# Last two channel blocks of a gated merge in token order, with the first norm's subtiles between their steps

## The edit

Channel blocks 0 to 5 run as before. Blocks 6 and 7 are done together: for each token block first channel block 6, then 7, and the four `ln1_mix(0, sub)` steps and `ln1_h(0, sub)` stand between them. Behind the merge there remain the four transposes and `ln1_mix(1, 0)` and `ln1_mix(1, 1)`, with the third transpose ahead of the first mix and the fourth ahead of the second. The gate weights get four buffers (A for block 0, B for odd blocks, C for even ones, D for block 7). C and D lie where the second up buffer was, so that buffer's first load is issued behind the merge instead of ahead of it. `mergedT` is tracked by token block for channel blocks 6 and 7. The arithmetic is the same.

```diff
             def load_wg(k, b):
-                dma("pool", wgs[b][0], wg_d.rearrange("(a c) p k n -> c p a k n", a=2)[k], writes=wgs[b][1])
+                w_ = wg_of(k)
+                dma("pool", w_[0], wg_d.rearrange("(a c) p k n -> c p a k n", a=2)[k], writes=w_[1])
+
+            def wg_of(k):
+                return wgs[0 if k == 0 else 3 if k == 7 else 1 if k % 2 else 2]
...
-            wup, wup_r = place(s, "wup", BF16, [2, 8, 512], 102400, nres=2)
+            wups = [place(s, "wupA", BF16, [8, 512], 102400)]
...
-            wup_ring.need(0)
+            wup_ring.load(0, 0)
+            wup_ring.nxt = 1
             wgs.append(place(s, "wgB", BF16, [2, 8, 128], 36864, nres=2))
+            wgs.append(place(s, "wgC", BF16, [2, 8, 128], 110592, nres=2))
+            wgs.append(place(s, "wgD", BF16, [2, 8, 128], 114688, nres=2))
...
-            for dc in range(8):
+            for dc in range(6):
                 wg_ring.need(dc)
...
-                if dc == 7:
+                if dc == 1:
                     mem.free("wgA")
-                    Rs.append(place(s, "R0", F32, [4, D], 135168, nres=4))
+                if dc == 5:
+                    wg_ring.need(6)
...
                 for tq in range(4):
...
-                    if dc == 7 and tq >= 1:
-                        ln1_mix(0, tq - 1)
-                        if tq >= 2:
-                            ln1_h(0, tq - 2)
+                    merge_block(dc, tq)
+            Rs.append(place(s, "R0", F32, [4, D], 135168, nres=4))
+            emit_scratch_casts(2)
+            for tq in range(4):
+                merge_block(6, tq)
+                if tq > 0:
+                    ln1_mix(0, tq - 1 if tq < 3 else 3)
+                if tq == 2:
+                    ln1_h(0, 0)
+                    ln1_mix(0, 2)
+                if tq == 3:
+                    ln1_h(0, 2)
+                merge_block(7, tq)
+                if tq == 2:
+                    ln1_h(0, 1)
+            ln1_h(0, 3)
+            mem.free("wgC", "wgD")
+            wups.append(place(s, "wupB", BF16, [8, 512], 110592))
+            wup_ring.need(0)
...
-            ln1_mix(0, 3)
             wdn_ring.need(0)
-            ln1_h(0, 2)
-            ln1_h(0, 3)
             ln1_tr(0, 0)
             ln1_tr(0, 1)
+            ln1_tr(0, 2)
             ln1_mix(1, 0)
-            ln1_tr(0, 2)
+            ln1_tr(0, 3)
             ln1_mix(1, 1)
-            ln1_tr(0, 3)
             load_vecb()
```

More of the change, by code:

```diff
@@ L923, in run_seq @@
                 finish_debug(reft, reft_r)
-            mergedT, mergedT_r = place(s, "mergedT", BF16, [8, S], 167936, nres=11)
+            mergedT, mergedT_r = place(s, "mergedT", BF16, [8, S], 167936, nres=14)
             wout, wout_r = place(s, "wout", BF16, [8, D], 151552)
-            wup, wup_r = place(s, "wup", BF16, [2, 8, 512], 102400, nres=2)
+            wups = [place(s, "wupA", BF16, [8, 512], 102400)]
             dma("sp", wout, wout_s, reads=wout_sr, writes=wout_r)
-            wup_ring = Ring(32, 2, lambda k, b: dma("sp", wup[:, b], wup_s[k % 8], reads=[wup_sr[k % 8]],
-                                                    writes=[wup_r[b]]))
-            wup_ring.need(0)
+            wup_ring = Ring(32, 2, lambda k, b: dma("sp", wups[b][0], wup_s[k % 8], reads=[wup_sr[k % 8]],
+                                                    writes=wups[b][1]))
+            wup_ring.load(0, 0)
+            wup_ring.nxt = 1
             wgs.append(place(s, "wgB", BF16, [2, 8, 128], 36864, nres=2))
+            wgs.append(place(s, "wgC", BF16, [2, 8, 128], 110592, nres=2))
+            wgs.append(place(s, "wgD", BF16, [2, 8, 128], 114688, nres=2))
             gts, gts_r = place(s, "gts", BF16, [2, 2, 512], 40960, nres=4)
@@ L984, in ln1_mix @@
                         mm(bk[:, :], mergedT[:, dc, tok], wout[:, dc, hs], dc == 0, dc == 7,
-                           mergedT_r[0:7] + [mergedT_r[7 + tq]] + wout_r, [br])
+                           mergedT_r[0:6] + [mergedT_r[6 + tq], mergedT_r[10 + tq]] + wout_r, [br])
                     kb.op("dve", (lambda bk, hs: lambda e: e.scalar_tensor_tensor(
@@ L1053, in ln2_norm, with gates @@
                     out_d[s, tok, :], R[:, :], Rr))
-            for dc in range(8):
+            def gates(dc, tq):
+                wgt, wgt_r = wg_of(dc)
+                cs = slice(tq * 512, (tq + 1) * 512)
+                gbuf = (dc * 4 + tq) % 2
+                for af in range(2):
+                    bk, br = next_bank()
+                    for kc in range(8):
+                        mm(bk[:, :], wgt[:, af, kc, :], xT[:, kc, cs], kc == 0, kc == 7,
+                           xr_of(tq) + [wgt_r[af]], [br])
+                    kb.op("act", (lambda bk, gbuf, af: lambda e: e.activation(
+                        out=gts[:, gbuf, af, :], in_=bk[:, :], func=AF.Sigmoid))(bk, gbuf, af),
+                        [br], [gts_r[gbuf * 2 + af]])
+                    bfree(br)
@@ new lines, in merge_block @@
+            def merge_block(dc, tq):
+                cs = slice(tq * 512, (tq + 1) * 512)
+                gbuf = (dc * 4 + tq) % 2
+                if dc > 0 or tq not in (1, 2):
+                    gates(dc, tq)
+                if dc == 0 and tq == 0:
+                    gates(0, 1)
+                bka, bra = next_bank()
+                for hp in range(4):
+                    mm(bka[:, :], wao[:, hp, dc * 128:(dc + 1) * 128], attnT[:, hp, cs], hp == 0, hp == 3,
+                       attnT_r[0:3] + [attnT_r[3 + tq]] + wao_r, [bra])
+                kb.op("dve", (lambda bka, gbuf: lambda e: e.tensor_tensor(
+                    out=t12[:, 0, :], in0=bka[:, :], in1=gts[:, gbuf, 0, :], op=ALU.mult))(bka, gbuf),
+                    [bra, gts_r[gbuf * 2]], [t12_r[0]])
+                bfree(bra)
+                if dc == 0 and tq == 1:
+                    gates(0, 2)
+                bkf, brf = next_bank()
+                for gq in range(4):
+                    mm(bkf[:, :], wfo[:, gq, dc * 128:(dc + 1) * 128], reft[:, gq, cs], gq == 0, gq == 3,
+                       reft_r[0::2] * (tq in (0, 3)) + reft_r[1::2] * (tq > 0) + wfo_r, [brf])
+                kb.op("dve", (lambda bkf, gbuf: lambda e: e.tensor_tensor(
+                    out=t12[:, 1, :], in0=bkf[:, :], in1=gts[:, gbuf, 1, :], op=ALU.mult))(bkf, gbuf),
+                    [brf, gts_r[gbuf * 2 + 1]], [t12_r[1]])
+                bfree(brf)
+                kb.op("dve", (lambda gbuf, dc, cs: lambda e: e.tensor_tensor(
+                    out=mergedT[:, dc, cs], in0=t12[:, 0, :], in1=t12[:, 1, :], op=ALU.add))(gbuf, dc, cs),
+                    [t12_r[0], t12_r[1]], [mergedT_r[dc if dc < 6 else 4 * dc - 18 + tq]])
@@ L1056, in run_seq @@
+            for dc in range(6):
                 wg_ring.need(dc)
-                emit_scratch_casts(1)
-                wgt, wgt_r = wgs[dc % 2]
-                if dc == 7:
+                if dc == 1:
                     mem.free("wgA")
-                    Rs.append(place(s, "R0", F32, [4, D], 135168, nres=4))
[L1062 to L1073, removed]
@@ L1075, in run_seq @@
-                for tq in range(4):
[L1076 to L1102, removed]
-                    if dc == 7 and tq >= 1:
-                        ln1_mix(0, tq - 1)
-                        if tq >= 2:
-                            ln1_h(0, tq - 2)
@@ new lines, in run_seq @@
+                if dc == 5:
+                    wg_ring.need(6)
+                if True:
+                    emit_scratch_casts(1)
+                for tq in range(4):
+                    merge_block(dc, tq)
[13 more added lines that the diff above has]
+                    ln1_h(0, 1)
@@ L1135, in up_fg @@
                     for dc in range(8):
-                        mm(bk[:, :], wup[:, ub, dc, j * 128:(j + 1) * 128], h1T[:, dc, :], dc == 0, dc == 7,
-                           h1T_r + [wup_r[ub]], [br])
+                        mm(bk[:, :], wups[ub][0][:, dc, j * 128:(j + 1) * 128], h1T[:, dc, :], dc == 0, dc == 7,
+                           h1T_r + wups[ub][1], [br])
                     rb = fc % 2
@@ L1263, in run_seq @@
                 stores.pop(0)()
-            mem.free("R0", "R1", "wup", "h1T", "vecb", "wdn", "hidT", "rr")
+            mem.free("R0", "R1", "wupA", "wupB", "h1T", "vecb", "wdn", "hidT", "rr")
     try:
```

## The program it belongs to

```python
def _token_mixing(x, ...):
    proj = einsum('bsd,de->bse', x, w_in)
    q, k, v, u_f = ...                      # 24 heads of 64; Fourier input of 512
    gate_a = sigmoid(proj[..., GA_OFF:GF_OFF])
    gate_f = sigmoid(proj[..., GF_OFF:IN_WIDTH])
    ...                                     # dilated window attention in three groups -> attn (512)
    y_attn = einsum('bse,ed->bsd', attn, w_attn_out)
    y_four = einsum('bse,ed->bsd', _fourier_mix(u_f), w_fourier_out)
    merged = gate_a * y_attn + gate_f * y_four
    return einsum('bsd,de->bse', merged, w_out)

mix = _token_mixing(h, ...)
h = _layer_norm(ALPHA * h + mix, ln1_g, ln1_b)
ff = square(relu(h @ w_up + b_up)) @ w_down + b_down
h = _layer_norm(ALPHA * h + ff, ln2_g, ln2_b)
# batch 16, sequence 2048, model width 1024, hidden width 4096, depth 1
```

## Where the time went without the edit

| | |
|---|---|
| time, median of 3 runs | 2208.69 us (2206.17 to 2210.0) |
| profiled execution, its own time | 2208.95 us |
| span of its slowest core (core 1) | 2207.4 us |
| spans of the 8 cores | 2188.7 to 2207.4 us |
| TensorE busy | 2084.6 us (94%) |
| VectorE busy | 1085.7 us (49%) |
| ScalarE busy | 694.0 us (31%) |
| mean granted TensorE clock, core 1 | 0.983 |
| chain that ended last, by engine | PE 85%; DMA 7%; DVE 4%; issue 2%; ACT 1% |

### Its profile

One profiled execution on the slowest core, in us unless ns is written; L12 is line 12 of the kernel. 1 busy time (PEld: TensorE's weight loads), 2 busy tenths in 40 slices (PEclk: granted clock), 3 DMA queues, 4 the chain that ended last, 5 costly groups with the idle time before them and its releaser, 6 DMA issues.

```text
span 2207.4 us, 39530 instructions; the slowest of 8 cores (2188.7 to 2207.4 us)
## 1 busy us (share of the span) xinstructions
PE 2084.6 (94%) x10866; PEld 990.6 (45%) x10866; DVE 1085.7 (49%) x1704; ACT 694.0 (31%) x1182; POOL 178.7 (8%) x234
## 2 busy tenths in 40 slices
PE   6999996899989999999999999989999999999997
PEld 2454443344444444444444544454444444444443
DVE  1235666434474555555232266675347535554543
ACT  1446543222232231413114465542221413132130
POOL 1000000000000010202020000000000002020011
PEclk9999998899999999999999999999999999999999
DMA  9428576574144454538731133246113345354352
GB/s 147 67 43 128 81 102 135 84 166 86 22 168 146 143 185 150 201 115 224 191 111 30 20 56 54 48 112 173 29 20 115 134 159 183 136 182 172 126 199 96
DMA packets 61500, 261.56 MB, mean 118 GB/s; under 512 B 8066, under 2 KB 19346, under 8 KB 41116
## 3 DMA queue, kind: packets, MB, share of 16 engines
q1 hardware_dynamic: 34116, 194.54, 26.1%
q0 software_dynamic: 27168, 64.49, 19.4%
HBM read 306.43 MB, written 35.91 MB: 155 GB/s over the span
## 4 chain that ended last, share of the span: by engine, by line
PE 85%; DMA 7%; DVE 4%; issue 2%; ACT 1%; POOL 0%; DVEq 0%; POOLq 0%; SPq 0%; ACTq 0%
PE bank L329 79%; PE bank L327 5%; DMA pool<-wup_s 3%; DMA pool<-den_s 1%; DMA pool<-xt 1%; DMA pool<-pool 1%; DMA pool<-wdn_s 1%; ACT pool L318 1%; PE bank L1017 1%; DVE pool L755 1%; DVE pool L1199 1%; DVE pool L561 0%; DVE pool L955 0%; DVE pool L1037 0%; DVE pool L1000 0%
## 5 line engine op out<-in xcount | busy, mean ns | idle before, releaser
L329 PE MATMUL bank<-pool 128*128 128x512 bf16 (+1 forms) x8892 | 1979.6, 379 | 55.3 <-DMA pool<-xt 20.7
L329 PEld LDWEIGHTS bank<-pool 128*128 128x128 bf16 x8892 | 870.3, 100 | 1052.3 <-issue 141.2
L318 ACT ACTIVATE pool<-bank 128x512 bf16<-128x512 f32 (+9 forms) x290 | 166.2, 581 | 346.8 <-PE bank L329 134.8
L1139 DVE TENSOR_SCALAR pool<-bank,pool 128x512 f32<-128x512 f32 x256 | 187.6, 748 | 140.4 <-PE bank L329 120.2
L1143 ACT ACTIVATE pool<-pool 128x512 bf16<-128x512 f32 x256 | 160.8, 630 | 280.7 <-DVE pool L1139 199.6
L327 PE MATMUL bank<-pool 64*128 64x256 bf16 (+8 forms) x1718 | 174.7, 245 | 45.9 <-DVE pool L701 32.1
L701 DVE TENSOR_TENSOR pool<-pool 128x448 bf16<-128x448 bf16 (+1 forms) x320 | 128.4, 408 | 155.4 <-ACT pool L691 151.3
L691 ACT ACTIVATE pool<-bank 128x448 bf16<-128x448 f32 (+1 forms) x320 | 172.8, 569 | 56.5 <-PE bank L327 45.5
L327 PEld LDWEIGHTS bank<-pool 128*65 128x65 bf16 (+2 forms) x1718 | 108.6, 104 | 134.6 <-issue 78.0
L755 DVE TENSOR_TENSOR pool<-bank,pool 65x512 f32<-65x512 f32 x128 | 129.2, 1021 | 77.8 <-PE bank L327 76.8
L1070 ACT ACTIVATE pool<-bank 128x512 bf16<-128x512 f32 x128 | 76.3, 598 | 272.5 <-PE bank L329 262.9
(11 more groups left out here) (44 smaller groups left out, 524.5 us busy)
## 6 DMA issues: line engine op xcount, KB each, us to landing
pool<-wup_s SPq DMA_DIRECT2D x64, 1024.0 KB, 6.6
pool<-wdn_s SPq DMA_DIRECT2D x64, 1024.0 KB, 4.9
pool<-x SPq DMA_DIRECT2D x32, 512.0 KB, 4.3
out<-pool SPq DMA_DIRECT2D x32, 512.0 KB, 5.5
pool<-wqk POOLq DMA_DIRECT2D x24, 512.0 KB, 6.3
wup_s<-wup POOLq DMA_DIRECT2D x8, 1024.0 KB, 13.3
pool<-rden_s SPq DMA_DIRECT2D x8, 1024.0 KB, 8.3
wdn_s<-wdn POOLq DMA_DIRECT2D x8, 1024.0 KB, 14.1
```

The lines of the kernel that those rows point to most:

```text
L318: return kb.op("act", lambda e: e.activation(out=out, in_=in_, func=AF.Copy), reads, writes)
L329: return kb.op("pe", lambda e: e.matmul(out, lhsT, rhs, start=start, stop=stop), reads, writes)
L1139: kb.op("dve", (lambda bk, rb, fc: lambda e: e.tensor_scalar(out=rr[:, rb, :], in0=bk[:, :], scalar1=pvec[:, BUP + fc:BUP + fc + 1], scala ...
```

## On the chip

The kernel now needs 0.66% less time.

| | before | after |
|---|---|---|
| time, median of 6 runs | 2209.35 us (2203.65 to 2217.94) | 2195.82 us (2188.37 to 2200.2) |
| ratio after/before, 95% interval | | 0.9934 [0.9906, 0.9961] |
| profiled execution, its own time | 2208.95 us | 2198.08 us |
| span of the slowest core | 2207.4 us (core 1) | 2196.5 us (core 0) |
| spans of the 8 cores | 2188.7 to 2207.4 us | 2170.2 to 2196.5 us |

The change makes the kernel 13.5 us faster by the medians, 0.66% by the ratio (its interval is 0.39 to 0.94%, some 9 to 21 us). Executions in which one die ran at a much lower granted clock are left out everywhere; of one experiment only the other die can be read, and that is said there.

What follows compares the result with a forecast made beforehand. TensorE was taken to bound the stage, idling in the merge and hand-over. From 2208.7 us, the 10.8 us of removed waits less about 1 us for returning weight waits, 9.7 us net, gave 2199 us, range 2194 to 2206.

Steps and rivals of the forecast that it cites:

- The mechanism: Merge and hand-over to the MLP: TensorE idles waiting for VectorE's norm subtiles; spreading them over the blocks removes 10.8 us.
- VectorE's chain as the reason for the waits: End of the merge: TensorE waits for VectorE before second and third transpose, 4.9 us in first sequence, 3.1 in second.
- The margin for the fourth: End of merge: fourth h step ends about 3.6 us after TensorE's last merge matmul; fourth transpose comes only at 5.3 us.
- The last copy of h1T hidden under a mix: Before the up projection: TensorE's wait for the last h1T copy, 1.4 us in each sequence, goes under the last mix.
- The sum, 4.9 + 1.4 + 3.1 + 1.4 = 10.8 us: Hand-over, both sequences: waits for VectorE of 4.9 and 3.1 us plus 1.4 us each for the h1T copy are saved.
- About 1 us given back in the MLP, in waits for weights: MLP: waits for weights come back and take about 1 us off the 10.8 us gain.
- The way to a slower kernel, by a late up load that holds back x and the vectors: After the merge: VectorE falls behind, banks stay full, TensorE waits 6 to 8 us per sequence: 2213 us; slower 0.07.

## Looking back

### Why the prediction was right, and what it sized too small

The prediction was 2199 us, in a range of 2194 to 2206, and the kernel was to get faster; measured were 2195.8 us against 2209.4, ratio 0.9934 [0.9906, 0.9961]. The forecast gain was 9.7 us, the measured one 13.5. The mechanism was right; the term for it was too small.

**The cause, as measured.** Before the change TensorE stood at the change from the merge to the up projection until VectorE had worked off the norm of four 128-token subtiles; from the first transpose to the first up matmul, the hand-over, it took 15.4 to 17.0 us. With the subtiles spread between the blocks of the merge it takes 8.9 to 9.2 us. The two hand-overs save 6.47 + 7.26 = 13.7 us on the mean of the cores, and the time fell by 13.5. Three runs bear this out. The new buffers and the late load in the old order changed nothing (ratio to before 1.0004 [0.9989, 1.002]). The new kernel with the 1 MB up load also at its old early place kept the whole gain (0.9931 [0.9907, 0.9955]). And the new kernel with the four subtiles moved behind the merge had 27.6 us of waits for VectorE and took 2223 us, 27 to 28 us more.

**VectorE's chain as the reason for the waits: right.** The prediction priced a subtile at 5.65 us and an h step at 1.2 us from the rows and placed the third h step about 0.5 us and the fourth about 3.6 us behind TensorE's last merge matmul. In the changed kernel, core 1, first sequence, they ended 1.3 and 4.5 us behind the start of the first transpose, which follows that matmul, so each was some 0.8 us later than forecast. The third transpose therefore was not quite hidden: it waited 0.4 us, on every core, and in the first sequence alone. The margin for the fourth was 0.85 us, not the 1.7 us forecast.

**The last copy of h1T hidden under a mix: right.** Its wait of 1.4 us per sequence is gone. With the transposes put back in their old places, and the subtiles still spread, it came back (1.43 us) and the hand-over took 10.3 us. With the old merge and only the transposes in their new places the hand-over grew longer, to 18.6 to 19.7 us on the four cores that could be read. So the spread carries most of the gain, and the new tail depends on it.

**The sum, 4.9 + 1.4 + 3.1 + 1.4 = 10.8 us: too small by about 3 us.** It took idle time from a list of waits and left out the clock. Over the first 15.5 us of fourteen of the sixteen hand-overs of the kernel before (8 cores, two sequences) the granted clock of TensorE reads 0.89; in all sixteen of the changed kernel, over 9 us, it reads 1.00. Slow matmuls count as busy. If they stand ahead of a wait for another engine, they fill a part of it and make it look short. TensorE on core 1, second sequence, in the kernel before:

```profile
1689.45 1.01 PE L1017 MATMUL bank<-pool 128*128 128x128 bf16 x8 [2.08 <-DVE pool L1000]
1690.26 4.89 PE L329 MATMUL bank<-pool 128*128 128x512 bf16 x16
1696.20 0.61 PE L1017 MATMUL bank<-pool 128*128 128x128 bf16 x8 [1.06 <-DVE pool L1000]
1696.64 3.62 PE L329 MATMUL bank<-pool 128*128 128x512 bf16 x16
```

The first mix took 4.89 us and the second 3.62, and the wait between them reads 1.06 us, where it was 2.7 us behind a mix at full clock (the first sequence of this core). The waits sum to 3.1 + 1.4 = 4.5 us, but the hand-over shrank from 15.4 to 8.9, 6.5 us. In the first sequence the clock had not fallen, and there the list came close: 4.9 + 1.4 = 6.3 us, of which 0.4 stayed, against 15.5 - 9.2 = 6.3 saved. Nine of the fourteen slow hand-overs are of this kind. In the other five the clock fell ahead of the second mix; there nothing hid the slow matmuls, and the hand-over was 1.3 to 1.6 us longer. On the mean of the cores these five make 0.9 us of the 13.7. The rest of what was missing is length that VectorE set and that the list of waits didn't show. With matmuls put into the idle moments of the old kernel, and VectorE's work untouched, the clock stayed at 1.00 and all sixteen hand-overs took 15.5 to 15.7 us.

The Trainium skill, on its page "TensorE: Matmul & The Clock Gate" (Part 1 and "HAM oscillation"), says that TensorE's clock gate passes half the pulses when the engine has been idle and all of them when it has been busy, and that a wait between short bursts of matmuls can throttle it again each time. The trace agrees: with the four subtiles moved behind the merge the clock read 0.50 through a stretch in which TensorE waited up to 6.6 us at a time, and 1.00 once it had worked again.

**About 1 us given back in the MLP, in waits for weights: in line, not shown.** TensorE's waits for up and down weights sum to 11.0 us before and 12.4 after, on the mean of the cores. That is one execution of each, and single cores differ by several us.

**The way to a slower kernel, by a late up load that holds back x and the vectors: it begins, and does no harm.** VectorE waited for a row of x in six of the sixteen hand-overs of the changed kernel, 0.97 us on core 1 in the first sequence and at most 3.1 us. With the late load in the old order of work it did in none. No wait of TensorE for a bank followed, and its new waits for up weights there were 0.6 and 0.2 us on core 1, where the fear was 6 to 8 us per sequence.

### What to carry to other kernels

Where one engine hands a tile to another at the end of a stage, measure the whole hand-over, from its first to its last instruction, against the work in it at full clock; the list of waits understates it when the waiting engine's clock has fallen. If the other engine's chain is the longer one, spread its work over the stage before, where it has slack. Do that before moving consumers forward: the same early transposes that saved 1.1 to 1.4 us per sequence after the spread cost 2.4 to 3.5 us without it, on the mean of the four cores that could be read.

### What the runs showed of the hardware

In the kernel before, TensorE stood idle for 2.1 to 2.2 us ahead of the second transpose. In nine of the sixteen hand-overs the granted clock went from 1.00 to 0.50 at the end of this idle moment or up to 1.1 us behind it, so one such moment came before the fall. In five it stayed at 1.00 there and fell near the end of the next one, of 2.7 us. In two it did not fall, with the same idle moments. With the idle moments cut to 1.1 to 1.3, 1.1 and 0.7 to 0.8 us by fillers it read 1.00 in 16 of 16. In the changed kernel, with one idle moment of 0.4 us or none, it read 1.00 in 16 of 16 too. Where the clock fell ahead of it, a transpose and the mix of 16 matmuls behind it took 5.4 us in place of 3.9 (core 5, second sequence).
